# Opening of a 256-slot gather stage: two slots placed ahead of a late projection product, and what follows that product moved behind them

## The chip, the core and the metric

The program runs on one core of a Trainium2 chip. The metric is the device time of one execution in microseconds (us), lower is better. Three runs of the kernel before gave 3494.62, 3486.42 and 3491.20 us, median 3491.2 us. Engines are named as the profile names them: PE (TensorE matmuls), PEld (its weight loads), DVE (VectorE), ACT (ScalarE), POOL (GpSimd), SP (SyncE, which here only issues DMAs).

## The reference, cut to what matters

Two blocks run one after the other on 256 tokens of width 1024; all is float32. The second block has two layers. Its second layer is a bidirectional gated linear attention (GLA) and then a PEER feed-forward, and the change lies where the one goes over into the other:

```python
def gla_readout(o, r, gn_g, w_out):            # end of the GLA mixer
    y = ((o - mu) * lax.rsqrt(var + LN_EPS)).reshape(bsz, t, GLA_V) * gn_g
    return (y.astype(r.dtype) * jax.nn.silu(r)) @ w_out   # r = h @ its columns of w_in

x = layer_norm_2(DN_ALPHA * x + g1 * mix_lat, ...)
h = x * (1.0 + s2) + sh2

def one_block(xb):                              # PEER, for 128 tokens at a time
    q = (xb @ w_q).reshape(128, 8, 2, 64)
    s = jnp.einsum('thpd,pkd->thpk', q, sub_keys)
    ...                                         # top 16 of 256 sums for each of 8 heads
    act = jax.nn.gelu(jnp.einsum('thkd,td->thk', u_tab[idx], xb)) * wts
    return jnp.einsum('thk,thkd->td', act, v_tab[idx])
```

Every token reads 8 x 16 = 128 rows of `u_tab` and 128 of `v_tab` by its own indices.

## The kernel before

The 256 tokens are two tiles of 128 (tile 0 and tile 1), one token to a partition. In the last stage a *slot* is one expert choice of one tile: POOL issues an indirect DMA (`gather_rows`, L1911) that fetches for each of 128 tokens one row of 8 KB (its u and v), 1 MB in all, into one of eight row buffers in `sb_arena`. DVE multiplies the u half with the token's h and sums it (L3300, the *dot*); ACT applies gelu (L3333), the weight (L3339) and makes a diagonal matrix of it (L3344); PE multiplies the diagonal with the v half and adds it to the tile's sum in PSUM (L3366). That product frees the buffer (`uv_free`). A tile has 128 slots, the stage 256 (after 512 of the layer before). POOL issues in slot order: slot n waits until slot n-8 has freed its buffer.

The stage's first eight gathers are written out in `gla` under `block.gpsimd`. Slots 0 to 7 need the first eight choices of head 0 (`first_idx_ready` 1). Two of the buffers lie over data of the GLA mixer that is still in use: slot 6's over the mixer's output `o`, so POOL waits at slot 6 for `yT_gla` 4, the end of the *turning* of tile 1's output (PE transposes it, `turn_y`, L3590; ACT copies it, `turned_y`, L3767); slot 7's lies over `hT`, the operand of the read-gate products, so POOL waits at slot 7 for `gla_proj` 14, which comes when ACT has read the last of these out. Slots 8 to 15 need the rest of head 0 (`first_idx_ready` 2), slots 16 and on `idx_ready`.

The read gates r of tile 1 are two products of eight matmuls each, for the columns of chunk 4 and chunk 5 of `b_w_in` (`rows_of("r", 4, 1)` and `rows_of("r", 5, 1)`, L3527; the trace has two records for each float32 matmul). ACT reads them out with Silu (`read_out`, L3728). When both are out, DVE multiplies tile 1's output with them (L3991, `y_gla` 2), then it is turned, and `out_part` (L3176) multiplies it with `b_w_out`. When `rows_of("r", 5, 1)` is complete, PE marks its weight slot as used, and SP then loads the second half of the query weights, `w_q1`, 2 MB, into that slot.

No scheduler orders the work: each engine runs its list as written. Beside the slots run *openings*, generators that yield a slot number; `Beside.upto(n)` runs a piece after slot n's own instructions as soon as its number is reached. Each of PE, ACT and DVE has one opening for what is left of the GLA mixer and the first search. A blocked piece holds all that stands behind it on its engine.

Of the kernel before, what the change touches and what calls it, by code (L numbers as in the profile page):

```python
# [3165 lines left out]
def yT_of(m):  # L3166
    return m.ring[:, 3, 2048:4096].rearrange("p (k t) -> p k t", k=KT)


def out_part(nc, pe, m, banks, ring, sums, t, n, cs):  # L3170

    w, where = ring.wait(pe, "b_w_out", n), sums[t, n]
    if cs[0] == 0:
        banks.wait_free(pe, where)
    for c in cs:
        last = nc.tensor.matmul(m.ps[:, where[0], :], yT_of(m)[:, c, t * P:(t + 1) * P], w[:, c, :], start=c == 0, stop=c == KT - 1)  # L3176
    if cs[-1] == KT - 1:
        banks.fill(last, where)
# [211 lines left out]
def gla(nc, d, m, M, banks, ring, ending, out_dram):  # L3390
# [10 lines left out]
    r = [m.part(0, D), m.H[:, 3, :]]  # L3401
# [47 lines left out]
    sums = banks.plan([(0, n) for n in range(2)], [0, 1])  # L3449
    back = banks.plan([(0, n) for n in range(2)], [6, 7])  # L3450
    first = Scores(nc, d, m, M, banks, ring, 1, 1, new_hT, Second.qT_of(m), m.late_keys[:, :], [4, 5, 6, 7])
# [12 lines left out]
    with nc.Block() as block:  # L3464
# [32 lines left out]
        def _(pe):  # L3497
# [18 lines left out]
            def done_with(where, chunk):  # L3516
                pe.wait_ge(M(f"bank_full{where[0]}"), where[1] + 1)
                ring.done(pe, "b_w_in", chunk)

            def rows_of(kind, chunk, t, cs=range(KT)):  # L3520

                w = ring.wait(pe, "b_w_in", chunk)
                where = proj[kind, chunk, t]
                if cs[0] == 0:
                    banks.wait_free(pe, where)
                for c in cs:
                    last = nc.tensor.matmul(m.ps[:, where[0], :], hT[:, c, t * P:(t + 1) * P], w[:, c, :], start=c == 0, stop=c == KT - 1)  # L3527
                if cs[-1] < KT - 1:
                    return
                banks.fill(last, where)  # L3530
                if t:
                    done_with(where, chunk)
# [52 lines left out]
            def turn_y(t, n):  # L3585
                where = turned[t, n]
                banks.wait_free(pe, where)
                for c in range(4):
                    at = (4 * n + c) * P
                    last = nc.tensor.transpose(m.ps[:, where[0], c * P:(c + 1) * P], o[:, t, at:at + P], m.const("ident"))  # L3590
                banks.fill(last, where)
# [19 lines left out]
            for i in range(2):  # L3611
                where = proj["kT", 0, i]
                banks.wait_free(pe, where)
                for half in range(2):
                    for t in range(TT):
                        h = 2 * i + half
# [69 lines left out]
                first.query(pe, h)  # L3686
                first.head_score(pe, h)
            rows_of("r", 4, 1, range(6, KT))
            rows_of("r", 5, 1)
            pe.wait_ge(M("y_gla"), 2)  # L3690
            for n in range(2):
                turn_y(1, n)

            def opening():
                for h in (2, 3):
                    yield h - 1
                    first.query(pe, h)
                yield 4
                pe.wait_ge(M("yT_gla"), 4)
                out_part(nc, pe, m, banks, ring, sums, 1, 0, range(2))  # L3700
                yield 5
                first.tensor(pe, 1)
                for i, n in enumerate((7, 9, 11)):
                    yield n
                    out_part(nc, pe, m, banks, ring, sums, 1, 0, range(2 * i + 2, 2 * i + 4))
                pe.wait_ge(M(f"bank_full{sums[1, 0][0]}"), sums[1, 0][1] + 1)
                ring.done(pe, "b_w_out", 0)

            rest.tensor(pe, opening())

        @block.scalar
        def _(act):
# [12 lines left out]
            def out(job, dst, func=ACT.Copy, scale=1.0):  # L3725
                where = proj[job]
                banks.wait_full(act, where)
                banks.free_chained(act, nc.scalar.activation(dst, m.ps[:, where[0], :], func, scale=scale), where)  # L3728
                act.sem_inc(M("gla_proj"), 1)
# [8 lines left out]
            def read_out(n, t):  # L3738
                out(("r", 4 + n, t), r[t][:, n * 512:(n + 1) * 512], ACT.Silu)
# [24 lines left out]
            def turned_y(t, n):  # L3764
                where = turned[t, n]
                banks.wait_full(act, where)
                ins = nc.scalar.activation(yT[:, 4 * n:4 * n + 4, t * P:(t + 1) * P],  # L3767
                                           m.ps[:, where[0], :].rearrange("p (c q) -> p c q", c=4), ACT.Copy)
                banks.free_chained(act, ins, where)
                act.sem_inc(M("yT_gla"), 1)  # L3770
# [55 lines left out]
            pair = FirstPair(nc, None, m, M, first.rows, first_place)  # L3826
            read_out(0, 1)
            pair.exp(act, 0)
            read_out(1, 1)

            def opening():
                yield 0
                for n in range(2):
                    turned_y(1, n)
                for h in (2, 3):
                    yield h + 1
                    first.query_out(act, h)
                yield 7
                for p in range(2):
                    first.score_out(act, (1, p))  # L3840
                yield 12
                pair.exp(act, 1)

            rest.scalar(act, opening())

        @block.vector
        def _(dve):
# [117 lines left out]
            x, h = m.X[:, 0, :], m.H[:, 0, :]  # L3965
# [8 lines left out]
            pair = FirstPair(nc, dve, m, M, first.rows, first_place)  # L3974
# [11 lines left out]
            def opening():  # L3986
                yield 0
                pair.split(0, 8)
                yield 1
                dve.wait_ge(M("gla_proj"), 14)  # L3990
                step(nc.vector.tensor_tensor(o[:, 1, :], o[:, 1, :], r[1], ALU.mult), "y_gla")  # L3991
                for n in range(2):
                    yield 3 + n
                    pair.find(0, n, 8)
                pair.index(0, 8, "first_idx_ready", 2)
                yield 5
                first.head_in(dve, 1)
                pair.greatest(1)
                yield 6
                pair.others(1)  # L4000
                first.head_done(dve, 1)
                yield 7
                pair.others_at(1)
                yield 8
                pair.add(1)
                pair.top_eight_at(1)
                yield 9
                pair.next_eight(1)
                yield 10
                pair.next_eight_at(1)  # L4010
                pair.split(1, 0)
                for n in range(2):
                    yield 11 + n
                    pair.find(1, n, 0)
                pair.index(1, 0, "idx_ready", SPLIT_PAIR + 1)
                pair.shifted(1)
                yield 13
                pair.weights(1, "wts_ready", SPLIT_PAIR + 1)

            rest.vector(dve, opening())  # L4020


# [129 lines left out]
```

## Time and profile before

| | us |
|---|---|
| median of three runs (3486.42 to 3494.62) | 3491.2 |
| profiled execution | 3485.68 |
| its span | 3483.8 |
| first gather of the last stage issued | 2809.48 |
| last gather of the last stage issued | 3453.7 |

Busy shares of the span are PE 91%, DVE 53%, ACT 32%, POOL 25%. Times within the span are counted from its start. A share of busy time is a mean over stages with different limits, so the rows below are taken from the opening of the last stage, engine by engine, and from the stretch that follows it up to the end.

### The profile page before, as it was taken

The page shows a single profiled execution, that of the slowest core. Times are in us where ns is not written, and L with a number is a line of the kernel's source. Part 1 is how long each engine was busy: PE and PEld are TensorE (multiplying, and loading weights), DVE is VectorE, ACT ScalarE, POOL GpSimd, SP SyncE. Part 2 cuts the span into 40 slices and gives each one's busy share as a digit, 9 for nine tenths or more (in the row PEclk, how much of TensorE's full clock was granted, in tenths as well). Part 3 has the DMA queues.
Part 4 walks back from the last instruction along what each step waited for, and adds up shares of the span by engine and source line. Part 5 has one row for each costly group of instructions (what it writes and reads, how often), then busy time and mean ns, then how long its engine had stood idle before and what let it go on. Part 6 is the DMA issues. An engine that isn't in the chain of part 4 may idle for free. (4 is left out here: it accounts for less than half of the span.)

```text
span 3483.8 us, 34309 instructions
## 1 busy us (share of the span) xinstructions
PE 3168.5 (91%) x11144; PEld 1408.3 (40%) x11144; DVE 1845.8 (53%) x4132; ACT 1124.2 (32%) x3013; POOL 881.1 (25%) x796
## 2 busy tenths in 40 slices
PE   9999999999999997999899888888988998987776
PEld 7565333433335433443344323333333543532222
DVE  7743102111221127676776776668764478667664
ACT  1331111110111114444444544445433334344333
POOL 0000000000000003444334544444441034444442
PEclk9999999999999999999999999999999999999999
DMA  9847999999999999999999999999998279999997
GB/s 406 359 179 298 426 428 427 427 424 427 417 428 427 402 427 400 412 421 421 409 412 412 421 415 421 416 406 419 420 420 358 103 296 420 418 415 421 422 417 332
DMA packets 155585, 1370.05 MB, mean 393 GB/s; under 512 B 18335, under 2 KB 18847, under 8 KB 23950
## 3 DMA queue, kind: packets, MB, share of 16 engines
q0 software_dynamic: 111360, 805.46, 56.0%
q1 hardware_dynamic: 44046, 562.36, 38.6%
q8 instruction: 94, 1.54, 0.2%
q14 instruction: 85, 0.70, 0.0%
HBM read 1366.60 MB, written 1.15 MB: 393 GB/s over the span
## 5 line engine op out<-in xcount | busy, mean ns | idle before, releaser
L3366 PE MATMUL ps<-sb_arena,sb_diag 128*128 128x512 f32 x3072 | 1481.9, 622 | 262.7 <-ACT sb_diag L3344 254.2
L1911 POOL DMA_INDIRECT sb_arena<-in_uv,sb_idx x768 | 868.4, 1131 | 2259.7 <-PE ps L3366 1037.7
L3300 DVE SCALAR_TENSOR_TENSOR sb_arena<-sb_arena,sb_H 128x1024 f32<-128x1024 f32 x768 | 941.4, 1226 | 581.3 <-DMA sb_arena<-in_uv,sb_idx 383.8
L3366 PEld LDWEIGHTS ps<-sb_arena,sb_diag 128*128 128x128 f32 x3072 | 564.2, 195 | 1125.4 <-ACT sb_diag L3344 565.9
L1572 PE MATMUL ps<-sb_ring,sb_arena 128*64 128x512 f32 x3072 | 675.1, 594 | 6.1 <-DMA sb_ring<-in_moe 6.1
L3333 ACT ACTIVATE sb_act<-sb_dots 128x1 f32<-128x1 f32 x768 | 155.1, 202 | 1010.1 <-DVE sb_arena L3300 996.2
L1572 PEld LDWEIGHTS ps<-sb_ring,sb_arena 128*64 128x64 f32 x3072 | 214.1, 137 | 445.6 <-issue 430.2
L1773 DVE TENSOR_SCALAR sb_arena<-ps 128x512 f32<-128x512 f32 x32 | 22.1, 692 | 585.3 <-PE ps L1572 569.9
L3344 ACT ACTIVATE sb_diag<-sb_consts,sb_act 128x128 f32<-128x128 f32 x768 | 308.8, 402 | 27.5 <-PE ps L3366 2.1
L3339 ACT ACTIVATE sb_act<-sb_act,sb_wts 128x1 f32<-128x1 f32 x768 | 226.7, 295 | 25.8
L183 PE MATMUL ps<-sb_ring,sb_arena 128*128 128x512 f32 x256 | 111.4, 593 | 1.6 <-DVE sb_arena L858 1.3
L1780 DVE TENSOR_SCALAR sb_arena<-ps 128x512 f32<-128x512 f32 x32 | 22.1, 692 | 157.9 <-PE ps L1572 157.9
L1689 ACT ACTIVATE sb_arena<-sb_arena 128x512 f32<-128x512 f32 x32 | 20.2, 631 | 249.6 <-DVE sb_arena L1773 249.6
L1683 ACT ACTIVATE sb_arena<-ps 128x512 f32<-128x512 f32 x32 | 19.1, 597 | 231.2 <-PE ps L1549 231.2
L1706 ACT ACTIVATE sb_arena<-ps 128x512 f32<-128x512 f32 x32 | 19.1, 597 | 226.9 <-PE ps L1572 226.9
L398 POOL DMA_DIRECT2D mod_rows<-sb_arena x24 | 12.5, 526 | 313.6 <-ACTq L384 313.6
L2541 PE MATMUL ps<-sb_ring 128*128 128x512 f32 x192 | 86.4, 593 | 0.0
L183 PE MATMUL ps<-sb_arena,sb_ring 128*128 128x256 f32 x352 | 76.9, 379 | 0.5 <-PE ps L361 0.3
L183 PEld LDWEIGHTS ps<-sb_ring,sb_arena 128*128 128x128 f32 x256 | 48.0, 190 | 60.2 <-issue 58.5
L183 PEld LDWEIGHTS ps<-sb_arena,sb_ring 128*128 128x128 f32 x352 | 66.5, 190 | 10.6 <-issue 1.8
L1549 PEld LDWEIGHTS ps<-sb_arena,sb_X 128*128 128x128 f32 x512 | 59.6, 191 | 27.1 <-issue 24.3
L1549 PE MATMUL ps<-sb_arena,sb_X 128*128 128x128 f32 x512 | 65.7, 281 | 2.3 <-DVE sb_arena L1740 1.2
(427 smaller groups left out, 2595.3 us busy)
## 6 DMA issues: line engine op xcount, KB each, us to landing
sb_ring<-in_moe SPq DMA_DIRECT2D x192, 2048.0 KB, 17.0
sb_ring<-in_w_mod SPq DMA_DIRECT2D x24, 2048.0 KB, 15.7
sb_ring<-in_w_in SPq DMA_DIRECT2D x10, 2048.0 KB, 16.6
sb_ring<-in_a_w_in SPq DMA_DIRECT2D x8, 2048.0 KB, 17.8
sb_ring<-in_b_w_in SPq DMA_DIRECT2D x8, 2048.0 KB, 11.8
sb_ring<-in_w_q SPq DMA_DIRECT2D x6, 2048.0 KB, 14.6
sb_arena<-in_uv,sb_idx POOLq DMA_INDIRECT x768
sb_ring<-in_a_w_out SPq DMA_DIRECT2D x4, 2048.0 KB, 18.5
```

Of the source, the lines that this page charges most:

```text
L183: last = nc.tensor.matmul(out, lhs, rhs, start=i == 0, stop=i == len(pairs) - 1)
L1549: last = nc.tensor.matmul(m.ps[:, 7, k * P:(k + 1) * P], m.X[:, t, c:c + P], x.both[:, t, :], start=t == 0, stop=t == TT - 1)
L1572: last = nc.tensor.matmul(m.ps[n * SLOTS:(n + 1) * SLOTS, bank, :], lhs(k + KT // 2 * (c % 2), n), w[:, k, n * 512:(n + 1) * 512], start=f ...
L1773: nc.vector.tensor_scalar(x.g, m.ps[:, 4, :], LIMIT, None, ALU.min).then_inc(M(name("g_ready", p)), 1)
L1780: nc.vector.tensor_scalar(x.u, m.ps[:, 5, :], LIMIT, -LIMIT, ALU.min, ALU.max).then_inc(M(name("u_ready", p)), 1)
L1911: pool.indirect_dma_start(row_buffer(m, n), None, d[f"uv{layer}"], bass.IndirectOffsetOnAxis(m.idx[:, pair % 2, k:k + 1], 0))\
L2541: last = nc.tensor.matmul(m.ps[:, where[0], :], lhs(k), w[:, k, :], start=k == 0, stop=k == KT - 1)
L3300: nc.vector.scalar_tensor_tensor(out=u, in0=u, scalar=1.0, in1=m.H[:, order[i], :], op0=ALU.mult, op1=ALU.mult, accum_out=m.dots[:, n_ % P ...
L3333: nc.scalar.activation(a, m.dots[:, n_ % PK:n_ % PK + 1], ACT.Gelu_apprx_tanh).then_inc(M("gelu_done"), 1)
L3339: nc.scalar.activation(a, a, ACT.Copy, scale=m.wts[:, pair % 2, k:k + 1]).then_inc(M("act_ready"), 1)
L3344: nc.scalar.activation(m.diag[n_ % DIAGS], m.const("ident"), ACT.Copy, scale=a).then_inc(M("diag_ready"), 1)
L3366: last = nc.tensor.matmul(out[h], m.diag[n_ % DIAGS], uv[b][:, D + h * 512:D + (h + 1) * 512], start=opens, stop=ends)
```

## The change

On PE, slots 0 and 1 no longer stand behind `rows_of("r", 5, 1)`: PE now does slot 0's product, the first four matmuls of r, slot 1's product, the other four, slot 2's product, and then waits for `y_gla` 2 and turns tile 1's output. On ACT the read-out of that product stands behind slot 1 and the copies of the turned output behind slot 2. On DVE the first half of the lookup of head 0 (`pair.find`) stands behind slot 1, and behind slot 2 come the wait for `gla_proj` 14, the multiplication with r, the second half of the lookup and the index (`first_idx_ready` 2), which came behind slot 4 before. The queries of heads 2 and 3, the scores of the second pair and the four parts of `out_part` move by one to three slots. POOL's and SP's code is as it was, with the same waits.

```diff
@@ tensor
             rows_of("r", 4, 1, range(6, KT))
-            rows_of("r", 5, 1)
-            pe.wait_ge(M("y_gla"), 2)
-            for n in range(2):
-                turn_y(1, n)
 
             def opening():
+                for half in range(2):
+                    yield half
+                    rows_of("r", 5, 1, range(4 * half, 4 * half + 4))
+                yield 2
+                pe.wait_ge(M("y_gla"), 2)
+                for n in range(2):
+                    turn_y(1, n)
                 for h in (2, 3):
-                    yield h - 1
+                    yield h + 2
                     first.query(pe, h)
-                yield 4
-                pe.wait_ge(M("yT_gla"), 4)
-                out_part(nc, pe, m, banks, ring, sums, 1, 0, range(2))
-                yield 5
-                first.tensor(pe, 1)
-                for i, n in enumerate((7, 9, 11)):
+                for i, n in enumerate((7, 8, 9, 10)):
                     yield n
-                    out_part(nc, pe, m, banks, ring, sums, 1, 0, range(2 * i + 2, 2 * i + 4))
+                    if i == 0:
+                        pe.wait_ge(M("yT_gla"), 4)
+                    if i == 1:
+                        first.tensor(pe, 1)
+                    out_part(nc, pe, m, banks, ring, sums, 1, 0, range(2 * i, 2 * i + 2))
@@ scalar
             pair.exp(act, 0)
-            read_out(1, 1)
 
             def opening():
-                yield 0
+                yield 1
+                read_out(1, 1)
+                yield 2
                 for n in range(2):
                     turned_y(1, n)
                 for h in (2, 3):
-                    yield h + 1
+                    yield h + 3
                     first.query_out(act, h)
-                yield 7
+                yield 9
                 for p in range(2):
                     first.score_out(act, (1, p))
@@ vector
                 yield 1
+                pair.find(0, 0, 8)
+                yield 2
                 dve.wait_ge(M("gla_proj"), 14)
                 step(nc.vector.tensor_tensor(o[:, 1, :], o[:, 1, :], r[1], ALU.mult), "y_gla")
-                for n in range(2):
-                    yield 3 + n
-                    pair.find(0, n, 8)
+                pair.find(0, 1, 8)
                 pair.index(0, 8, "first_idx_ready", 2)
```

In PE's program at the start of the stage (L3527 the read-gate product, L3366 the product of a slot, L3590 the transposes of tile 1's output), as matmuls in order:

```order
 L183 MATMUL ps<-sb_ring 128x128 x8
 L1976 MATMUL ps<-sb_late_keys,sb_ring 128x128 x2
-L3527 MATMUL ps<-sb_ring,sb_arena 128x512 x10
+L3527 MATMUL ps<-sb_ring,sb_arena 128x512 x2
+L3366 MATMUL ps<-sb_arena,sb_diag 128x512 x2
+L3527 MATMUL ps<-sb_ring,sb_arena 128x512 x4
+L3366 MATMUL ps<-sb_arena,sb_diag 128x512 x2
+L3527 MATMUL ps<-sb_ring,sb_arena 128x512 x4
+L3366 MATMUL ps<-sb_arena,sb_diag 128x512 x2
 L3590 MATMUL ps<-sb_consts,sb_arena 128x128 x8
 L3366 MATMUL ps<-sb_arena,sb_diag 128x512 x4
```

Two of the ten L3527 matmuls (the end of chunk 4) stay where they were; the eight of chunk 5 now stand behind slot 0 and slot 1, and the transposes behind slot 2.

In ACT's program before, from the read-out of chunk 5 (L3728, with the load of Silu's table) to the copies of the turned output (L3767), with slot 0 between:

```order
L3728 ACT_TABLE_LOAD
L3728 ACTIVATE sb_H<-ps 128x512
L3333 ACT_TABLE_LOAD
L3333 ACTIVATE sb_act<-sb_dots 128x1
L3339 ACTIVATE sb_act<-sb_act,sb_wts 128x1
L3344 ACTIVATE sb_diag<-sb_consts,sb_act 128x128
L3767 ACTIVATE sb_ring<-ps 128x4x128 x2
```

And of the change, from slot 1's gelu on (slot 0 stands ahead of it; L3730 is now the read-out and L3769 the copies):

```order
L3333 ACTIVATE sb_act<-sb_dots 128x1
L3339 ACTIVATE sb_act<-sb_act,sb_wts 128x1
L3344 ACTIVATE sb_diag<-sb_consts,sb_act 128x128
L3730 ACT_TABLE_LOAD
L3730 ACTIVATE sb_H<-ps 128x512
L3333 ACT_TABLE_LOAD
L3333 ACTIVATE sb_act<-sb_dots 128x1
L3339 ACTIVATE sb_act<-sb_act,sb_wts 128x1
L3344 ACTIVATE sb_diag<-sb_consts,sb_act 128x128
L3769 ACTIVATE sb_ring<-ps 128x4x128 x2
```

The read-out with its table now stands between slots 1 and 2, a second load of gelu's table behind it, and the copies that POOL's slot 6 waits for come after slot 2's diagonal.

## Rows read from the trace of the kernel before

**Rows 1.** Windows of 20 us: engines' busy time, granted clock, DMA share, GB/s.
```profile
core 0: us, PE busy (x) PEld busy (x) DVE busy (x) ACT busy (x) POOL busy (x), PEclk, DMA share, GB/s
2840.00:2860.00 20.00, 19.70 (x53) 8.73 (x50) 18.37 (x54) 10.66 (x30) 8.84 (x8) 1.00 1.01 416
...
3440.00:3460.00 20.00, 15.99 (x34) 5.52 (x33) 9.98 (x17) 7.20 (x24) 5.62 (x6) 1.00 1.01 421
```
**Rows 2.** Timeline of POOL, opening: start, us, instruction [idle before <-releaser].
```profile
2809.48 0.94 POOL L1911 DMA_INDIRECT sb_arena<-in_uv,sb_idx  x1 [157.08 <-DVE sb_idx L2234]
...
2815.91 0.94 POOL L1911 DMA_INDIRECT sb_arena<-in_uv,sb_idx  x1 [0.31 <-issue]
2824.16 0.94 POOL L1911 DMA_INDIRECT sb_arena<-in_uv,sb_idx  x1 [7.31 <-ACTq L3770]
...
2833.80 1.96 POOL L1911 DMA_INDIRECT sb_arena<-in_uv,sb_idx  x1 [7.47 <-DVE sb_idx L2291]
...
2854.13 1.89 POOL L1911 DMA_INDIRECT sb_arena<-in_uv,sb_idx  x1 [8.29 <-DVE sb_idx L2291]
```
**Rows 3.** Timeline of DVE, opening: dots L3300, multiplication with r L3991.
```profile
2816.42 1.23 DVE L3300 SCALAR_TENSOR_TENSOR sb_arena<-sb_arena,sb_H 128x1024 f32<-128x1024 f32 x1 [1.81 <-DMA sb_arena<-in_uv,sb_idx]
...
2818.89 1.23 DVE L3300 SCALAR_TENSOR_TENSOR sb_arena<-sb_arena,sb_H 128x1024 f32<-128x1024 f32 x1 [0.53 <-DMA sb_arena<-in_uv,sb_idx]
...
2820.04 1.22 DVE L3991 TENSOR_TENSOR sb_arena<-sb_arena,sb_H 128x1024 f32<-128x1024 f32 x1
...
2828.10 1.22 DVE L3300 SCALAR_TENSOR_TENSOR sb_arena<-sb_arena,sb_H 128x1024 f32<-128x1024 f32 x1 [5.47 <-DMA sb_arena<-in_uv,sb_idx]
...
2836.23 1.23 DVE L3300 SCALAR_TENSOR_TENSOR sb_arena<-sb_arena,sb_H 128x1024 f32<-128x1024 f32 x1 [0.19 <-DVE sb_H L2241]
```
**Rows 4.** Timeline of SP: the load of w_q1's second half.
```profile
2817.61 0.33 SPq L152 DMA_DIRECT2D sb_ring<-in_w_q  x1
```
**Rows 5.** Timeline of PE, opening; x counts records, two for each matmul.
```profile
2808.10 1.98 PE L3527 MATMUL ps<-sb_ring,sb_arena 128*128 128x512 f32 x4
2810.39 7.10 PE L3527 MATMUL ps<-sb_ring,sb_arena 128*128 128x512 f32 x16 [0.30 <-PE ps L3527]
2821.32 1.09 PE L3590 MATMUL ps<-sb_consts,sb_arena 128*128 128x128 f32 x8 [3.83 <-DVE sb_arena L3991]
2822.25 5.29 PE L3366 MATMUL ps<-sb_arena,sb_diag 128*128 128x512 f32 x8
```
**Rows 6.** Timeline of ACT, opening.
```profile
2817.53 0.60 ACT L3728 ACTIVATE sb_H<-ps 128x512 f32<-128x512 f32 x1 [3.26 <-PE ps L3527]
2818.24 1.28 ACT L3333 ACT_TABLE_LOAD   x1
2819.53 0.20 ACT L3333 ACTIVATE sb_act<-sb_dots 128x1 f32<-128x1 f32 x1
...
2829.37 0.20 ACT L3333 ACTIVATE sb_act<-sb_dots 128x1 f32<-128x1 f32 x1 [4.09 <-DVE sb_arena L3300]
...
2829.93 0.40 ACT L3344 ACTIVATE sb_diag<-sb_consts,sb_act 128x128 f32<-128x128 f32 x1
```
**Rows 7.** Windows of 1 us at the opening, columns as in Rows 1.
```profile
2810.00:2811.00 1.00, 0.70 (x3) 0.41 (x3) 0.75 (x3) 0.77 (x2) 0.69 (x2) 1.00 0.00 0
2811.00:2812.00 1.00, 1.00 (x4) 0.46 (x3) 0.93 (x4) 1.00 (x1) 0.87 (x1) 1.00 1.06 139
...
2822.00:2823.00 1.00, 1.00 (x6) 0.76 (x5) 0.63 (x2) 0.86 (x2) 0.00 (x0) 0.83 1.02 434
...
2824.00:2825.00 1.00, 1.00 (x2) 0.29 (x1) 0.00 (x0) 0.91 (x4) 0.84 (x1) 0.50 1.06 451
...
2826.00:2827.00 1.00, 1.00 (x4) 0.43 (x3) 0.00 (x0) 0.00 (x0) 0.33 (x1) 0.96 1.02 434
```
**Rows 8.** Windows of 5 us behind the opening, columns as in Rows 1.
```profile
2835.00:2840.00 5.00, 5.00 (x17) 2.09 (x18) 4.42 (x17) 1.80 (x6) 3.78 (x5) 1.00 1.00 398
...
2855.00:2860.00 5.00, 4.70 (x12) 1.98 (x11) 4.49 (x16) 3.17 (x8) 4.09 (x4) 1.00 0.99 392
```

## The prediction, made before the changed kernel was run

> **What bounds the kernel now.** I read the windows first. From 2840 us, just behind the opening, to 3460 us the 31 windows of 20 us all show a DMA share of 1.00 to 1.02 [rows 1]: the last stage is as long as its gathers take to come through the DMA engines. The pace is that of the first two dots, each of which waits for a DMA: 2818.89 - 2816.42 = 2.47 us for a gather of 1.05 MB, or 425 GB/s [rows 3].
>
> Next the timelines of POOL and DVE. The reader is to see that no time is lost to the DMA engines in the opening either, though POOL stands still twice (7.31 us before slot 6, 7.47 us before slot 8) [rows 2]. Slot 0's data come at 2816.42 [rows 3]. Six more gathers at 2.47 us and the 2.10 MB of `w_q1`, which SP issues at 2817.61 [rows 4] and which take 4.94 us at the same rate, make 2816.42 + 14.82 + 4.94 = 2836.18; slot 6's dot starts at 2836.23 [rows 3]. So the data came without a gap, and the 5.47 us that DVE waits before slot 3 [rows 3] are the query weights passing. POOL issued slot 6 at 2824.16 [rows 2], 12 us before its data could come: that is the slack of the wait for the turning.
>
> Thus what PE, ACT and DVE do in the opening costs nothing as long as POOL issues in time. The stage ends later by the time for which the DMA engines run dry, and can hardly end sooner: the bytes are the same, and nothing ahead of 2809.48, where POOL issues slot 0, is touched.
>
> **The change, part by part.** No arithmetic is removed or added; one pair of table loads more on ACT (Silu behind slot 1, gelu again behind that). What counts is the chain that ends in the turning, because POOL issues in order and slots 7, 8 and all others queue behind slot 6's wait.
>
> *Slot 0 first on PE.* PE is now done with chunk 4 at 2808.10 + 1.98 = 2810.08 [rows 5] and then waits for slot 0's diagonal. Slot 3 shows how long that takes from the start of a dot: 2828.10 [rows 3] to 2829.93 + 0.40 = 2830.33 [rows 6], 2.23 us. So slot 0's is there at 2816.42 + 2.23 = 2818.65. For 8.6 us PE does nothing, where before it did the whole chunk 5 from 2810.39 to 2817.49 [rows 5].
>
> *Chunk 5 between the slots.* A record takes 7.10 / 16 = 0.444 us [rows 5]. Up to the end of chunk 5 stand 4 + 8 + 4 + 8 = 24 records: 10.65 us, to 2829.30 in place of 2817.49. Slot 1's diagonal (2818.89 + 2.23 = 2821.12) is there in time.
>
> *Read-out, table, slot 2, turning.* In the rows before, the read-out starts 0.04 us behind PE, takes 0.60, the table load starts 0.11 later and takes 1.28 [rows 6]; gelu, weight and diagonal take 0.96 (2829.37 to 2830.33) [rows 6]. Slot 2's diagonal, now behind them, is at 2829.30 + 0.04 + 0.60 + 0.11 + 1.28 + 0.96 = 2832.29. Its four records take 1.78, so the transposes start at 2834.07. DVE's multiplication with r (1.22 us [rows 3]) starts when the read-out ends at 2829.94 and is done by 2831.2, off this path. From the start of the transposes (2821.32 [rows 5]) to POOL's slot 6 (2824.16 [rows 2]) it took 2.84 us. Slot 6 is issued at 2836.91, 12.75 us later than before.
>
> *What the DMA engines do meanwhile.* With `w_q1` no longer between slots 2 and 3, slot 5 lands at 2816.42 + 5 x 2.47 = 2828.77. SP can issue `w_q1` only when chunk 5 is complete, at about 2829.4, so the query weights fill a part of the hole instead of delaying slot 3: their 4.94 us cost nothing more. Then slot 6 is waited for. From an idle queue the first gather took 2816.42 - 2809.48 = 6.94 us from issue to dot [rows 2, 3]. So slot 6 lands at 2843.85 in place of 2836.23: **7.6 us** lost. This refill has two bounds. The DMA engines begin in the microsecond from 2811 [rows 7], at least 1.5 us behind the issue; with the full rate from then on slot 6 would land 1.5 + 2.47 = 4.0 us behind its issue, and the loss would be 4.7. I take the 6.94, as that is a gather into an idle queue with others close behind it, which is the case here.
>
> The Trainium skill (DMA: Bandwidth & Descriptors, section Anatomy of one DMA — SWDGE (gpsimd) path) gives a fixed 2.0 us plus the bytes over 436 GB/s. By it slot 6 would land 4.4 us behind its issue, and the estimate of the loss would be 5.1 us; the trace's first gather took 2.5 us more than this.
>
> *PE's clock.* Before, PE idled 3.83 us [rows 5]. About 1.4 us after it took up work the granted clock went from 1.00 to 0.50 (2.4 to 1.2 GHz), from 2822.7 to 2826.0: 0.34 + 3 + 0.08 = 3.4 us by the windows [rows 7], in which half the work, 1.7 us, was lost. The first eight L3366 records took 5.29 us, where 8 x 0.444 is 3.55 [rows 5]. In the change PE idles 8.6 us before slot 0, and 2.9 us before slot 2. For the first I count one such stretch, 1.7 us; for the second, shorter than the one seen, a third of it, 0.6. Nothing at all and two full stretches (3.4 us) are the ends. All of it lies on the chain: **2.3 us**.
>
> *The tables.* The Trainium skill (ScalarE: Activation LUTs, section What ACT_TABLE_LOAD costs) speaks against this change: a switch costs the load and a drain of about 1.38 us, 2.66 us together. By it the estimate for the chain would be 1.4 us longer. Here the load took 1.28 us and gelu started 0.01 us behind it [rows 6]; so the sum holds 1.28.
>
> *Moved, at nothing.* DVE is held behind slot 2 until 2829.9, and slots 3 to 5 with it, though their data come by 2828.8. Behind the multiplication the second half of the lookup and the index follow, then three dots of 1.23 us [rows 3] each, about 2836.3: before slot 6's data. The index for slot 8 is there by 2832.5, ahead of its issue. The queries and output parts of PE fall into its waits for data. If the cover were gone, each dot would cost 1.23 us.
>
> **Sum:** 7.6 + 2.3 = 9.9 us. The stage is full from slot 6 to its end, so nothing gives it back. The profiled execution took 3485.7 us (span 3483.8 and 1.9 around it) and would take 3495.6. It lies 5.5 us below the median; on the median of 3491.2 the forecast is **3501 us**.
>
> **Rivals.**
> *Smaller hole.* The queue refills as fast as the lower bound says and the clock stays: 4.7 to 7 us, 3496 to 3498. For it: the first DMA packets come in less than 2 us. Against it: slot 0's 6.94 us and the 0.50 clock. The fixed 2.0 us of the Trainium skill's page on DMA point this way.
>
> *Taken back later.* A later wait for something that the change does not move swallows the delay: 3491. For it: POOL waits 8.29 us for indices before slot 16 [rows 2]. Against it: DMA is full in those 20 us too [rows 1], and this wait moves with slots 5 to 12, so with the delay.
>
> *Not slower: the search comes sooner.* `w_q1` out of the way lets slots 3 to 5 land up to 4.9 us earlier, and the indices of slots 8 and 16 follow sooner. It decides if slot 6 is issued before the queue runs dry, at about 2826, and if the DMA engines were starved at slots 8 and 16 before. They moved 398 and 392 GB/s in the two windows there [rows 8], against 425: 27 x 5 us and 33 x 5 us, 0.3 MB, 0.7 us to gain; 3490.5. Slot 6 comes 11 us too late for it by the chain above.
>
> *A longer hole.* Two full clock stretches at slot 0, one at slot 2 and a wait of PE for the queries moved behind slots 4 and 5: over 12.5 us, 3504 and more. For it: an idle of 8.6 us has no example in these rows. Against it: the one stretch seen ended after 3.4 us. The drain on the Trainium skill's page on ScalarE would point this way.
>
> **How the numbers follow.** A measurement of this kernel tells about 0.2%, 7 us, from no change. Forecast (7 to 12.5 us later, 3498 to 3504) 0.70; smaller hole 0.13; taken back 0.06; search sooner 0.06, of which 0.04 to end over 0.2% faster, since it needs the spread of the runs (8 us) as well; longer hole 0.05. Slower: 0.70 + 0.05 = 0.75; the same: 0.13 + 0.06 + 0.02 = 0.21; faster: 0.04. The range runs from 3491, which takes in the smaller hole with the runs' spread, to 3508, the forecast's upper end with 4 us of spread.
>
> **What would show it.** Right: POOL's slot 6 at 2836 to 2841 with about 20 us idle before it; 1 us windows with a DMA share near 0 at about 2828 to 2831 and again before 2839; slot 6's dot at 2843 to 2848; PE idle from 2810 to 2818.7; `w_q1` issued at 2829 to 2832; every 20 us window behind as full as before. Wrong: slot 6 issued by 2828, a DMA share of 1.00 through the opening, or a last gather issued no later than 3454.

## The result and the profile after

The changed kernel takes 3499.0 us (median of 10 runs, 3496.4 to 3501.6) where the kernel before, timed beside it, takes 3490.9 us (10 runs, 3486.3 to 3495.8): a ratio of 1.0024, 95% interval 1.0016 to 1.0032, or 8.1 us by the medians and 5.6 to 11.2 us by the interval. The forecast was 3501 us.

The profiled execution took 3497.3 us (span 3495.4) against 3485.7 (3483.8). The last gather shows where the time is. These are POOL's issues of slots 0, 5, 6 and 16 and of the last gather, in the timeline of after (start, us, instruction, idle before and its releaser):

```profile
2809.80 0.94 POOL L1911 DMA_INDIRECT sb_arena<-in_uv,sb_idx  x1 [157.04 <-DVE sb_idx L2234]
...
2816.22 1.45 POOL L1911 DMA_INDIRECT sb_arena<-in_uv,sb_idx  x1 [0.30 <-issue]
2840.97 0.94 POOL L1911 DMA_INDIRECT sb_arena<-in_uv,sb_idx  x1 [23.29 <-ACTq L3772]
...
2865.40 1.89 POOL L1911 DMA_INDIRECT sb_arena<-in_uv,sb_idx  x1 [9.99 <-PE ps L3366]
...
3465.27 0.94 POOL L1911 DMA_INDIRECT sb_arena<-in_uv,sb_idx  x1 [1.55 <-PE ps L3366]
```

Slot 0 is issued 0.3 us later than in [rows 2], slot 6 is issued 31.17 us behind it in place of 14.68, and POOL stands still for 23.29 us in place of 7.31. The last gather was issued at 3453.74 before: from the first gather to the last the stage takes 655.47 us in place of 644.26, 11.2 us more, which is nearly the whole 11.6 us between the two executions. That this is more than the 8.1 us of the medians comes from the choice of executions: the profiled one of before lies 5.3 us under its median, that of after 1.7 us.

What the DMA engines did meanwhile stands in windows of 2 us of after (columns as in [rows 1]):

```profile
2827.00:2829.00 2.00, 2.00 (x6) 0.91 (x5) 0.00 (x0) 0.00 (x0) 0.00 (x0) 1.00 0.45 188
2829.00:2831.00 2.00, 1.98 (x5) 0.57 (x3) 0.00 (x0) 0.00 (x0) 0.00 (x0) 1.00 0.00 0
2831.00:2833.00 2.00, 0.00 (x0) 0.00 (x0) 1.27 (x2) 1.88 (x2) 0.00 (x0) 1.00 0.71 139
2833.00:2835.00 2.00, 0.97 (x1) 0.50 (x2) 1.86 (x5) 0.90 (x3) 0.00 (x0) 0.51 0.78 319
2835.00:2837.00 2.00, 2.00 (x4) 0.90 (x3) 2.00 (x5) 0.00 (x0) 0.00 (x0) 0.50 0.99 426
2837.00:2839.00 2.00, 2.00 (x8) 1.40 (x7) 1.69 (x8) 0.30 (x1) 0.00 (x0) 0.50 0.39 164
2839.00:2841.00 2.00, 0.51 (x3) 0.11 (x1) 0.00 (x0) 1.56 (x5) 0.03 (x1) 0.78 0.00 0
2841.00:2843.00 2.00, 1.72 (x4) 0.87 (x5) 0.00 (x0) 1.80 (x7) 1.70 (x2) 1.00 0.37 57
2843.00:2845.00 2.00, 2.00 (x7) 0.94 (x6) 0.00 (x0) 0.00 (x0) 1.39 (x3) 1.00 0.83 315
...
2860.00:2880.00 20.00, 19.70 (x62) 9.77 (x61) 17.95 (x59) 9.24 (x25) 9.42 (x9) 1.00 1.00 400
3440.00:3460.00 20.00, 16.00 (x33) 5.42 (x32) 9.87 (x16) 7.29 (x25) 7.50 (x8) 1.00 1.01 422
```

The last column is to be read against the pace of 425 GB/s. What the nine windows lack of it is 2 x (237 + 425 + 286 + 106 - 1 + 261 + 425 + 368 + 110) = 4434 GB/s x us, which is 10.4 us of DMA time. Behind them the share is 0.99 to 1.02 in every window of 20 us up to 3460; the 400 GB/s from 2860 are hardly a new loss, as before moved 392 at the same slots ([rows 8], from 2855). So the loss can be read from one column, and nothing gives it back. No packet at all is in flight in 6.7 us. The other 3.7 us are about half the two ends, where the DMA engines run out of work one after the other (188 and 164 GB/s), and half the slow starts of the two refills (139 and 319, then 57 and 315 GB/s).

The chain that ends in slot 6's issue, on PE, ACT, DVE and SP, in the timelines of after:

```profile
2818.12 3.75 PE L3366 MATMUL ps<-sb_arena,sb_diag 128*128 128x512 f32 x4 [7.73 <-ACT sb_diag L3344]
2821.66 4.17 PE L3527 MATMUL ps<-sb_ring,sb_arena 128*128 128x512 f32 x8
2825.67 1.88 PE L3366 MATMUL ps<-sb_arena,sb_diag 128*128 128x512 f32 x4
2827.38 3.60 PE L3527 MATMUL ps<-sb_ring,sb_arena 128*128 128x512 f32 x8
2834.03 3.78 PE L3366 MATMUL ps<-sb_arena,sb_diag 128*128 128x512 f32 x4 [3.05 <-ACT sb_diag L3344]
2837.60 1.92 PE L3590 MATMUL ps<-sb_consts,sb_arena 128*128 128x128 f32 x8
2841.28 3.70 PE L3366 MATMUL ps<-sb_arena,sb_diag 128*128 128x512 f32 x8 [1.77 <-ACT sb_diag L3344]
```
```profile
2817.47 0.40 ACT L3344 ACTIVATE sb_diag<-sb_consts,sb_act 128x128 f32<-128x128 f32 x1
...
2831.02 0.60 ACT L3730 ACTIVATE sb_H<-ps 128x512 f32<-128x512 f32 x1 [8.45 <-PE ps L3527]
2831.72 1.28 ACT L3333 ACT_TABLE_LOAD   x1
2833.01 0.20 ACT L3333 ACTIVATE sb_act<-sb_dots 128x1 f32<-128x1 f32 x1
...
2833.57 0.40 ACT L3344 ACTIVATE sb_diag<-sb_consts,sb_act 128x128 f32<-128x128 f32 x1
2838.70 0.60 ACT L3769 ACTIVATE sb_ring<-ps 128x512 f32<-128x512 f32 x1 [4.72 <-PE ps L3590]
```
```profile
2815.64 1.23 DVE L3300 SCALAR_TENSOR_TENSOR sb_arena<-sb_arena,sb_H 128x1024 f32<-128x1024 f32 x1 [0.71 <-DMA sb_arena<-in_uv,sb_idx]
...
2831.69 1.23 DVE L3996 TENSOR_TENSOR sb_arena<-sb_arena,sb_H 128x1024 f32<-128x1024 f32 x1 [8.75 <-ACTq L3731]
...
2846.66 1.23 DVE L3300 SCALAR_TENSOR_TENSOR sb_arena<-sb_arena,sb_H 128x1024 f32<-128x1024 f32 x1 [7.93 <-issue]
```
```profile
2831.10 0.33 SPq L152 DMA_DIRECT2D sb_ring<-in_w_q  x1
```

PE stands still until slot 0's diagonal is there, does slot 0, half of chunk 5, slot 1 and the other half, and waits 3.05 us for slot 2's diagonal, which ACT makes behind the read-out and the table load. Then come slot 2, the transposes, the copies, and slot 6. The first and the fifth row of PE show four L3366 records in 3.75 and 3.78 us, the third the same four in 1.88: the first and the fifth ran at half clock. One more view of after, windows of 1 us, shows when:

```profile
2812.00:2813.00 1.00, 0.00 (x0) 0.00 (x0) 0.93 (x4) 0.41 (x1) 0.69 (x2) 0.78 0.72 270
2813.00:2814.00 1.00, 0.00 (x0) 0.00 (x0) 0.93 (x8) 0.91 (x2) 0.69 (x2) 0.50 1.00 418
...
2822.00:2823.00 1.00, 1.00 (x2) 0.34 (x2) 0.94 (x2) 0.57 (x1) 0.00 (x0) 0.60 0.98 401
```

The granted clock fell from 1.00 to 0.50 (1.2 of 2.4 GHz) while PE stood still, and rose again late in the window from 2822 (its mean is 0.60), 4.7 us after PE had taken up work.

### The profile page after: what moved, and what is told of

Same layout as the page of the kernel before. It is cut to its first block and busy times, and to the rows that moved or that the text cites. A ratio compares the mean times of both kernels' runs of the same rounds, so it can differ in the third digit from the quotient of the medians.

```text
span 3495.4 us, 34310 instructions
## 1 busy us (share of the span) xinstructions
PE 3165.4 (91%) x11144; PEld 1407.6 (40%) x11144; DVE 1846.0 (53%) x4132; ACT 1123.9 (32%) x3014; POOL 875.4 (25%) x796
## 5 line engine op out<-in xcount | busy, mean ns | idle before, releaser
L3366 PE MATMUL ps<-sb_arena,sb_diag 128*128 128x512 f32 x3072 | 1477.0, 620 | 280.8 <-ACT sb_diag L3344 279.1
L3300 DVE SCALAR_TENSOR_TENSOR sb_arena<-sb_arena,sb_H 128x1024 f32<-128x1024 f32 x768 | 941.4, 1226 | 582.1 <-DMA sb_arena<-in_uv,sb_idx 381.3
L3366 PEld LDWEIGHTS ps<-sb_arena,sb_diag 128*128 128x128 f32 x3072 | 561.8, 194 | 1140.1 <-ACT sb_diag L3344 573.1
L398 POOL DMA_DIRECT2D mod_rows<-sb_arena x24 | 12.5, 527 | 313.8 <-ACTq L384 313.8
L183 PEld LDWEIGHTS ps<-sb_arena,sb_ring 128*128 128x128 f32 x352 | 66.5, 190 | 10.6 <-issue 1.8
```

The costliest lines, as they stand in the source:

```text
L183: last = nc.tensor.matmul(out, lhs, rhs, start=i == 0, stop=i == len(pairs) - 1)
L3300: nc.vector.scalar_tensor_tensor(out=u, in0=u, scalar=1.0, in1=m.H[:, order[i], :], op0=ALU.mult, op1=ALU.mult, accum_out=m.dots[:, n_ % P ...
L3366: last = nc.tensor.matmul(out[h], m.diag[n_ % DIAGS], uv[b][:, D + h * 512:D + (h + 1) * 512], start=opens, stop=ends)
```

## The experiments

My theory was: slot 6's wait leaves the DMA engines without work, and the stage ends later by just that. The rivals were that something else moved with the rows of the program does it (the later indices, DVE held behind the multiplication, PE's work in another order), and that half of the loss is the clock. For each kernel the table has the distance from slot 0's issue to slot 6's, the length of the stage (first to last gather issue), how much later than before so many MB were through the DMA engines, counted from slot 0's issue (summed from the packets of the trace), and the ratio to the kernel before. The start of the stage itself varied between 2809.5 and 2816.3 us from one execution to another, so the stage is compared and not the span. Each stage length is that of one execution. In seven of the eight kernels it lies further from before's 644.26 than the ratio says, by 0.7 to 2.8 us, so that before's own is probably a short one of its kind.

| kernel | slot 6 behind slot 0, us | stage, us | later at 9 / 20 / 60 / 268 MB, us | ratio, 95% |
|---|---|---|---|---|
| before | 14.68 | 644.26 | | |
| after | 31.17 | 655.47 | 10.8 / 10.9 / 11.0 / 10.6 | 1.0024 [1.0016, 1.0032] |
| e1_own_buffer | 8.01 | 649.99 | 3.1 / 3.6 / 6.2 / 4.1 | 1.0019 [1.0010, 1.0028] |
| e2_chunk5_first | 20.80 | 646.65 | 1.1 / 2.3 / 2.2 / 2.0 | 1.0005 [0.9996, 1.0014] |
| e3_late_slot6 | 32.09 | 656.77 | 11.8 / 11.8 / 11.8 / 12.2 | 1.0033 [1.0021, 1.0046] |
| e4_pe_busy | 28.60 | 654.12 | 8.2 / 9.5 / 9.6 / 10.6 | 1.0025 [1.0016, 1.0034] |
| e5_late_slot4 | 26.89 | 651.67 | 6.5 / 6.7 / 6.6 / 8.0 | 1.0016 [1.0007, 1.0025] |
| e6_own_spaced | 7.98 | 652.07 | 3.4 / 3.7 / 9.0 / 7.6 | 1.0015 [1.0006, 1.0024] |
| e7_own_busy | 7.67 | 648.98 | 2.0 / 3.5 / 4.0 / 4.5 | 1.0008 [0.9999, 1.0017] |

**The hole alone: e3 and e5.** The kernel before, with its own order on every engine; only POOL's slot 6 waits for the product of slot 5 (e3) or slot 3 (e5) as well.

```diff
                     pool.wait_ge(M("yT_gla"), 4)
+                    pool.wait_ge(M("uv_free"), start + 6)
```

In e5 the added line has `start + 4`.

> The kernel before with one wait more on POOL: slot 6's gather waits also until slot 5's product is done. Nothing else of the change is in it. Theory (hole): slot 5's product ends at about 2839.6, so slot 6 is issued there, as late as in the changed kernel, and lands 5.7 to 6.9 us later: 9 to 10.5 us over before, ratio 1.0026 to 1.0030. Rival (the moved work on PE, ACT and DVE makes the loss): no more than 2 us over before, ratio 1.0006 or less.

> The kernel before with one wait more on POOL: slot 6's gather waits until slot 3's product is done (in the run with the longer wait it was slot 5's). In the profiles so far the stage's lag behind the kernel before is what slot 6's issue stands from slot 0's issue, less 20.6 us (28.6, 31.2 and 32.1 us gave 8.0, 10.6 and 11.5), and none at 14.7. Theory (hole, one for one): slot 3's product ends some 25 us behind slot 0's issue, so the lag is about 4.3 us, ratio 1.0012. Rival (what costs is PE's late start on its turning, queries and output parts, and the hole only hides it): PE is not late here, so no more than 1 us, ratio 1.0003 or less.

Slot 6 and the windows of e3 (POOL's timeline, then windows with the columns of [rows 1]):

```profile
2844.82 0.94 POOL L1911 DMA_INDIRECT sb_arena<-in_uv,sb_idx  x1 [24.73 <-PE ps L3366]
```
```profile
2836.00:2838.00 2.00, 2.00 (x14) 1.52 (x13) 1.73 (x5) 1.17 (x4) 0.00 (x0) 1.00 0.04 16
2838.00:2845.00 7.00, 6.67 (x23) 2.85 (x21) 1.45 (x8) 0.90 (x3) 0.18 (x1) 1.00 0.00 0
2845.00:2847.00 2.00, 0.00 (x0) 0.00 (x0) 0.00 (x0) 0.00 (x0) 1.69 (x2) 1.00 0.47 66
2847.00:2849.00 2.00, 0.00 (x0) 0.00 (x0) 0.00 (x0) 0.00 (x0) 1.40 (x2) 0.50 0.83 332
```

The hole of e3 is in one piece (no packet for 8.9 us, and after a first few none for another 0.5), the refill again takes 2 us at 66 GB/s and 2 us at 332, and the stage is 12.5 us longer; e5's is 7.4 us longer. The theory held in both: a late slot 6 does it, with nothing else changed. Over after, e3, e4 and e5 what is lost at 9 MB is the distance from slot 0 to slot 6 less about 20.6 us (31.17, 32.09, 28.60 and 26.89 give 10.6, 11.5, 8.0 and 6.3; measured 10.8, 11.8, 8.2 and 6.5). This tells the true slack of before: 20.6 - 14.7 = 6 us. In both slot 6 came about 2 us later than I had reckoned: e3's ratio of 1.0033 lies above the 1.0026 to 1.0030 expected (its interval holds them), and e5's 4.3 us of loss became 6.5.

**The order on PE: e2.** The change, with chunk 5 and its read-out put back ahead of slot 0; the turning stays behind slot 2, the queries, scores and output parts where the change has them.

```diff
             rows_of("r", 4, 1, range(6, KT))
+            rows_of("r", 5, 1)
             def opening():
-                for half in range(2):
-                    yield half
-                    rows_of("r", 5, 1, range(4 * half, 4 * half + 4))
                 yield 2
...
             pair.exp(act, 0)
+            read_out(1, 1)
             def opening():
-                yield 1
-                read_out(1, 1)
                 yield 2
```

> The changed kernel, but the read-gate product of chunk 5 stays whole ahead of slot 0 on PE, and its read-out ahead of slot 0 on ACT, as before; the turning stays behind slot 2 and DVE's multiplication and lookup as in the change. Theory (hole): chunk 5 is complete at about 2817.5, so slot 6 is issued at 2829 to 2831, the query weights again run between the gathers, and the DMA engines have work until about 2832: no hole, ratio 1.000 (0 to 1 us over before). Rival (what costs is that the turning stands behind slots 0 to 2, wherever chunk 5 is): slot 6 is 5 to 7 us later than before and the time is 5 us over before, ratio 1.0015.

Slots 0 and 6 of e2, in POOL's timeline:

```profile
2816.26 0.94 POOL L1911 DMA_INDIRECT sb_arena<-in_uv,sb_idx  x1 [158.80 <-DVE sb_idx L2234]
...
2837.06 0.94 POOL L1911 DMA_INDIRECT sb_arena<-in_uv,sb_idx  x1 [13.44 <-ACTq L3770]
```

The turning behind slot 2 alone makes slot 6 6.1 us later than before, as the theory and its rival both had it, and about what the slack allows: the DMA engines are never without a packet, but from 2838 to 2846 they move 295 to 365 GB/s, which is 1.8 us of DMA time short of the pace. The stage is 2.4 us longer and the time cannot be told from before; the rival's 1.0015 lies just outside the interval. So the rest of the rearranged work costs little, and the halves of chunk 5 behind the slots are the costly part.

**Without the wait: e1.** The change, with slot 6 gathered into a buffer of its own (half of a ring slot), so that it need not wait for the turning but only for the read-out ahead of chunk 5's (`gla_proj` 13). Slot 7 waits for chunk 5's own (`gla_proj` 14), as in both kernels. The scratch of the first search, which lay in that ring slot, moves to the room of `w_gate`, and ACT waits for slot 6's product ahead of the second pair's scores (this product ends at 2853.5 in e1, and PE's scores, which ACT needs there, only after 2858). Slot 6 of the stage is number 518 with the 512 of the layer before.

```diff
+OWN = 518
...
+    if n == OWN:
+        return m.ring[:, 4, 2048:4096]
...
                 if k == 6:
-                    pool.wait_ge(M("yT_gla"), 4)
+                    pool.wait_ge(M("gla_proj"), 13)
...
                 yield 9
+                act.wait_ge(M("uv_free"), OWN + 1)
```

> The changed kernel, but slot 6's gather goes to a buffer of its own (in the upper half of ring slot 4, the first search's scratch moved to make room), so POOL no longer waits there for the turning of tile 1's output; slot 7 still waits for gla_proj 14, the read-out of chunk 5. Theory (the loss is the time the DMA engines run dry behind slot 6's wait): slot 6 is issued at about 2817.5 us right behind slot 5, slot 7 at about 2832; seven gathers keep the DMA engines busy to about 2830 and the query weights take over at about 2832.5, so the hole shrinks from about 7 us to 2 to 3 us: 2 to 4 us over before, ratio 1.0006 to 1.0011. Rival (the moved work itself costs: the dots of slots 3 to 5 held on DVE, the second pair of table loads, the later output parts): nothing of this is touched, so still 8 us over before, ratio 1.0023.

Slots 6, 7, 16 and 17 in POOL's timeline of e1, then ACT's gelu of slot 3, then PE's, then windows of 2 us (columns as in [rows 1]):

```profile
2819.42 0.94 POOL L1914 DMA_INDIRECT sb_ring<-in_uv,sb_idx  x1 [0.30 <-issue]
2833.93 1.30 POOL L1914 DMA_INDIRECT sb_arena<-in_uv,sb_idx  x1 [13.57 <-ACTq L3735]
...
2859.41 0.94 POOL L1914 DMA_INDIRECT sb_arena<-in_uv,sb_idx  x1 [3.00 <-PE ps L3370]
2863.20 0.94 POOL L1914 DMA_INDIRECT sb_arena<-in_uv,sb_idx  x1 [2.84 <-PE ps L3370]
```
```profile
2841.77 0.20 ACT L3337 ACTIVATE sb_act<-sb_dots 128x1 f32<-128x1 f32 x1
```
```profile
2842.78 3.70 PE L3370 MATMUL ps<-sb_arena,sb_diag 128*128 128x512 f32 x8 [1.77 <-ACT sb_diag L3348]
...
2868.38 7.11 PE L3370 MATMUL ps<-sb_arena,sb_diag 128*128 128x512 f32 x16 [0.30 <-PE ps L3180]
```
```profile
2864.00:2866.00 2.00, 2.00 (x6) 0.95 (x5) 1.74 (x5) 1.91 (x5) 0.13 (x1) 1.00 0.73 168
2866.00:2868.00 2.00, 2.00 (x5) 0.57 (x3) 0.00 (x0) 1.18 (x4) 0.94 (x1) 1.00 0.98 414
2868.00:2870.00 2.00, 1.70 (x5) 0.87 (x5) 1.73 (x6) 0.00 (x0) 0.00 (x0) 1.00 0.88 234
2870.00:2872.00 2.00, 2.00 (x6) 0.88 (x5) 1.97 (x11) 0.90 (x3) 1.00 (x1) 1.00 0.75 311
2872.00:2874.00 2.00, 2.00 (x6) 0.83 (x5) 2.00 (x10) 0.77 (x3) 1.61 (x1) 1.00 0.81 221
```

The first part came as expected: the hole shrinks to about 1 us, and 9 MB are through 3.1 us later instead of 10.8. The time did not follow: 1.0019 against the 1.0006 to 1.0011 I expected. From 2842.78 PE works with one gap of 0.30 us, and POOL, gather after gather, waits for PE to free a buffer; in four of the five windows shown the DMA engines fall to 168 to 311 GB/s, and another 3 us are lost by 60 MB. So the change has a second bound, and the rival (the moved work itself costs) is right in part: its 1.0023 lies within e1's interval, and only the trace shows that the hole is gone and something else has come in its place. PE has idled 7.56 + 3.05 + 1.77 us in the opening, has no spare time there (19.70 of 20 us busy in [rows 1] already), and is late for the buffers. That DVE holds slots 3 to 5 is not what keeps PE: slot 3's dot ends at 2836.8, and its gelu starts only at 2841.77, behind the copies of the turned output. In the changed kernel PE's lateness is hidden, since the gathers themselves come 11 us later.

**PE's clock: e4, e7 and e6.** Eight vain matmuls of chunk 5 ahead of slot 0, overwritten later, in the change (e4) and in e1 (e7), so that PE does not stand still; and e1 with the output parts behind slots 7, 9, 11 and 12 (e6).

```diff
+            w, where = ring.wait(pe, "b_w_in", 5), proj["r", 5, 1]
+            banks.wait_free(pe, where)
+            for c in range(KT):
+                nc.tensor.matmul(m.ps[:, where[0], :], hT[:, c, P:2 * P], w[:, c, :], start=c == 0, stop=c == KT - 1)
```
```diff
-                for i, n in enumerate((7, 8, 9, 10)):
+                for i, n in enumerate((7, 9, 11, 12)):
+                    if i == 1:
+                        yield 8
+                        first.tensor(pe, 1)
                     yield n
...
-                    if i == 1:
-                        first.tensor(pe, 1)
```

> The changed kernel with eight matmuls more on PE: chunk 5's product is done once in vain where PE idled before slot 0 (same operands, same bank, written over later). It measures the clock's part. Theory (a granted clock of 0.50 lies on the chain to slot 6): the clock stays at 1.00 for slot 0 and the first half of chunk 5, and slot 6 is issued 2.0 to 2.5 us earlier than in the change, at about 2838.5 (if the second stretch at 0.50, at slot 2, goes too, 5 us earlier); the time falls by as much, to 4 to 6 us over before, ratio 1.0012 to 1.0017. Rival (the clock is off the path, since PE waits for ACT again at slot 2): slot 6 is issued as late as in the change and the ratio stays at 1.0023.

> The changed kernel with slot 6's gather in a buffer of its own and with chunk 5's product done once in vain on PE before slot 0, so that PE's clock does not fall there. Theory (once the hole is gone, PE's lateness bounds the opening): PE is 2.5 us sooner at chunk 5's end and at all that follows; slot 7 is issued 2 us sooner, so the first hole is nearly gone and the second loss falls to about 1 us: 1 to 2.5 us over before, ratio 1.0003 to 1.0007. Rival (the clock is hidden, as in the run with PE busy and the common buffer, whose ratio was that of the change): 5.5 to 6.5 us, ratio 1.0016 to 1.0019.

> The changed kernel with slot 6's gather in a buffer of its own, and the four output parts on PE behind slots 7, 9, 11 and 12 in place of 7, 8, 9 and 10. With the own buffer alone the lag was 2.5 us at slot 8 and grew by 3.6 us at slots 16 to 24, where POOL waited for PE to free buffers. Theory (PE, late by its two idles and the low clock, does a slot and an output part in 3.4 us at slots 7 to 10 and cannot keep up with 2.47 us): with the parts apart the second loss falls to 1.5 us or less, 2.5 to 4 us over before, ratio 1.0007 to 1.0012. Rival (buffers come free late because the dots of slots 3 to 5 are held on DVE, not because of the output parts): as with the own buffer alone, 5.5 to 6.5 us, ratio 1.0016 to 1.0019.

Slots 0 and 2 on PE in the timeline of e4, and slots 6 and 16 on POOL:

```profile
2821.97 1.96 PE L3366 MATMUL ps<-sb_arena,sb_diag 128*128 128x512 f32 x4 [1.12 <-ACT sb_diag L3344]
...
2835.55 2.72 PE L3366 MATMUL ps<-sb_arena,sb_diag 128*128 128x512 f32 x4 [3.04 <-ACT sb_diag L3344]
```
```profile
2841.42 0.93 POOL L1911 DMA_INDIRECT sb_arena<-in_uv,sb_idx  x1 [21.24 <-ACTq L3776]
...
2866.94 1.89 POOL L1911 DMA_INDIRECT sb_arena<-in_uv,sb_idx  x1 [11.20 <-DVE sb_idx L2291]
```

Slot 0 now takes 1.96 us in place of 3.75, and slot 6 comes 2.57 us sooner behind slot 0; this much of the chain was the first stretch at half clock. Of those 2.57 us the stage keeps 1.35 and the time nothing that can be told: the lag of 8.2 us at 9 MB has grown to 9.5 at 20 MB. It grows at slot 16, which waits 11.20 us for its indices from DVE, and not for PE; behind that issue the DMA engines move 197 and 307 GB/s in the windows from 2868 and 2870. DVE had waited 1.55 us for slot 11's data, up to 2861.45; why these came late is not shown. My expectation for its time (1.0012 to 1.0017) missed, and the rival's 1.0023 fits it, though slot 6 did come sooner. With slot 6 in its own buffer the same matmuls gave 1.0008 against e1's 1.0019, as expected in kind (1.0003 to 1.0007 was the number); the intervals overlap and the two stages differ by 1.0 us alone, so that the clock's share in PE's lateness is likely and not shown. Spacing the output parts (e6) did not help: 1.0015, whose interval holds the expectation (1.0007 to 1.0012) and the rival (1.0016 to 1.0019), and a stage of 7.8 us over before. It is no clean test: in its profiled execution the clock fell once more, at 2840, and slots 3 and 4 took 5.38 us on PE in place of 3.70. Why e1, e6 and e7 wander by up to 2 us between 60 and 268 MB stays open but for one part: before moved only 392 GB/s in its window from 3040 to 3060, and there, between 91 and 111 MB, the lags of after, e1, e2 and e6 fall by 0.9 to 1.5 us.

None of these kernels beats the one before. In it the DMA engines have no hole from slot 0 on, so that the order of PE's work in the opening has nothing to win there.

## Why the prediction was right

**What bounds the stage.** Right, and e3 with e5 show it: the stage is longer by the DMA time that is lost, and the lag of after stays between 9.4 and 11.1 us from 9 MB to the end. One row was named that does not show it: slot 6's dot at 2836.23 was released by DVE's own work ([rows 3]), not by its data. Slot 5's dot did wait for its data in before, and the same sum gives 2833.71 for it, so the reading holds:

```profile
2833.73 1.23 DVE L3300 SCALAR_TENSOR_TENSOR sb_arena<-sb_arena,sb_H 128x1024 f32<-128x1024 f32 x1 [0.20 <-DMA sb_arena<-in_uv,sb_idx]
```

One reading was too coarse. "12 us before its data could come: that is the slack of the wait for the turning" counts to the data's arrival; the refill has to come off it, and 6 us are left. The sum was not touched, as it followed the chain to the data.

**The chain to slot 6.** Its parts came as predicted, to within a microsecond each: diagonal of slot 0 at 2817.87 (2818.65 predicted), chunk 5 complete at 2831.0 (2829.3, and the clock on top), read-out 0.04 us behind, table load 1.28, slot 2's diagonal 2.99 us behind chunk 5 as predicted, `w_q1` at 2831.10 in the hole, DVE's multiplication off the path. Gelu started 0.01 us behind the table load as in [rows 6]. The Trainium skill (ScalarE: Activation LUTs, section What ACT_TABLE_LOAD costs) has a drain of about 1.38 us with each switch; the trace of after does not show one either.

**The clock: mis-sized.** Predicted 1.7 + 0.6 = 2.3 us. Slot 0's product and the first half of chunk 5 took 3.54 + 4.01 us, slot 1's and the second half 1.71 + 3.60: 2.2 us lost. Slot 2's product took 3.57 us, 1.9 over slot 1's, and from the transposes to slot 6 it took 3.37 us in place of 2.84. Together 4.6 us, twice the term. The step that failed is "a third of it, 0.6", which measured 2.4: a wait of 3.05 us (2.99 by the prediction's own terms, not 2.9), shorter than the 3.83 us of [rows 5], came with the lower clock from 2833 to 2839.9, and all of slot 2 and the transposes ran under it. Both times the clock fell while PE still stood, and not 1.4 us after it took up work as in [rows 7], so the products ran at 0.50 from their first record.

**The refill: mis-sized the other way.** Slot 6's dot came 5.69 us behind its issue (5.68 in e3), not 6.94; the predicted range of 4.0 to 6.94 held it. By the Trainium skill (DMA: Bandwidth & Descriptors, section Anatomy of one DMA — SWDGE (gpsimd) path) 4.4 us were estimated; both refills took 1.3 us more than that. Slot 0's own data came 5.84 us behind the issue this time.

**The sum.** Predicted 9.9 us; slot 6's dot stands 36.86 us behind slot 0's issue in place of 26.75, 10.1 us. That it fits so well is partly luck: the clock term's 2.3 us too little, the earlier slot 0 (1.1 us) and the shorter refill (1.25 us) cancel. By the medians of the runs 8.1 us, within the forecast's 7 to 12.5.

**Cover that was not there.** "The queries and output parts of PE fall into its waits for data" is wrong: from slot 3 on PE has next to no waits left (in e1 one of 0.30 us up to 2875). It cost next to nothing, as the lag of after grows by only 0.2 us from 9 to 60 MB; that the hole hides PE's lateness is inferred from e1, where the hole is gone, and not shown by itself.

**The rivals.** *Smaller hole* fell: 10.4 us of DMA time. *Taken back later* fell by the lag column of after. *Search sooner* fell as argued: slot 6 came 11 us too late for it. *A longer hole* had its full clock stretch at slot 2 right; a second one at slot 0 and the wait for the queries did not come.

## What to carry to other kernels

Where a stage is as long as its transfers, ask of every rearrangement ahead of it one question: is each in-order issue still made a full refill (here 5.7 us from issue to dot) before the queue runs dry? The GB/s column against the steady pace, summed over the windows of a hole, gives the loss before any theory of its cause. And when the wait is taken away, look who is next: an engine that was busy for 19.70 of 20 us beside the transfers has no room to make up for idling in the opening.

## What the runs showed of the hardware

A DMA queue that has run dry gives no full pace at once: the first 2 us behind the issue brought 57 GB/s (after) and 66 GB/s (e3) against 425, the next 2 us 315 and 332. Nor does it end at full pace: the windows of 2 us in which the work of after ran out brought 188 and 164 GB/s. So a hole costs some 2 us (after: 3.7 us for two) beyond the time in which nothing is in flight (e3: 9.4 us empty, 11.8 lost).

PE's granted clock fell to 0.50 at waits of PE: while PE was standing still in after (from 2812 and again from 2833) and in e3 (from 2847), and 1.1 to 1.4 us after it had taken up work again in before ([rows 7]), e4 and e7. In after it was back at 1.00 4.7 us after PE had taken up work at slot 0, so that the wait was paid for in the products behind it (1.8 us for the four records of one slot). Not every wait was: the 1.77 us before slot 3 in after were followed by a clock of 1.00.
